# Attention masks and a triangle made by GpSimd instead of loaded, and one weight chunk loaded into an idle buffer

**Profiler page.** The page is one execution under the profiler, slowest core; times in us unless marked ns, Lnnn a source line. Parts: engine busy times, 40 slices in busy tenths (PEclk is TensorE's granted clock), DMA queues, the critical chain, the costliest instruction groups (busy, mean ns, idle before and its releaser), DMA issues.

```text
span 1686.8 us, 26337 instructions
## 1 busy us (share of the span) xinstructions
PE 1671.6 (99%) x9878; PEld 1443.3 (86%) x9878; DVE 1206.8 (72%) x1790; ACT 1035.9 (61%) x1905; POOL 698.7 (41%) x662
## 2 busy tenths in 40 slices
PE   8999999999999999999999999999999999999998
PEld 8968888889968988888888979888898889798886
DVE  7887799958868899857664647666576647476653
ACT  6787766656786766565554657554555536575543
POOL 4154167601255177407650052663066600527630
PEclk9999999999999999999999999999999999999999
DMA  8925586575816675649756626866496665367662
GB/s 243 237 77 175 138 235 177 175 224 155 248 25 201 167 208 164 235 127 256 193 187 213 220 81 177 223 172 225 128 250 186 188 226 197 103 154 213 182 213 75
DMA packets 416354, 306.67 MB, mean 182 GB/s; under 512 B 10179, under 2 KB 369013, under 8 KB 416226
## 3 DMA queue, kind: packets, MB, share of 16 engines
q1 hardware_dynamic: 415536, 304.44, 61.9%
q0 software_dynamic: 688, 0.53, 0.1%
q10 hardware_dynamic: 2, 0.00, 0.0%
HBM read 303.89 MB, written 1.05 MB: 181 GB/s over the span
## 4 chain that ended last, share of the span: by engine, by line
PE 91%; DVE 2%; DMA 2%; ACT 2%; POOL 1%; issue 1%; SPq 1%; DVEq 0%; ACTq 0%; POOLq 0%
PE bank L1587 31%; PE bank L1592 15%; PE bank L1703 9%; PE bank L1705 9%; PE bank L1704 9%; PE bank L1666 3%; PE bank L1655 3%; PE bank L1663 3%; DMA raw<-in_w_in 2%; DVE whl L1019 1%; PE bank L1636 1%; PE bank L1909 1%; PE bank L1585 1%; PE bank L1878 1%; PE bank L1586 1%; PE bank L1591 1%
## 5 line engine op out<-in xcount | busy, mean ns | idle before, releaser
L1019 DVE TENSOR_TENSOR whl<-raw,whl 128x1024 fp32r<-128x1024 f32 (+2 forms) x572 | 740.9, 1318 | 175.3 <-ACT whl L616 170.9
L616 ACT ACTIVATE whl<-raw 128x1024 fp32r<-128x1024 f32 (+2 forms) x572 | 581.7, 1039 | 165.0 <-PE bank L1705 101.8
L1587 PE MATMUL bank<-hsA,whl 128*128 128x512 f32 x2112 | 668.5, 396 | 0.0
L1592 PEld LDWEIGHTS bank<-hsA,whl 128*128 128x128 f32 x2112 | 396.8, 188 | 92.5
L1592 PE MATMUL bank<-hsA,whl 128*128 128x256 f32 x2112 | 415.2, 278 | 0.0
L1587 PEld LDWEIGHTS bank<-hsA,whl 128*128 128x128 f32 x2112 | 324.4, 189 | 2.7 <-issue 2.3
L616 ACT ACTIVATE low<-bank 128x256 f32<-128x256 f32 (+1 forms) x356 | 133.3, 379 | 256.4 <-PE bank L1587 236.8
L1447 POOL TENSOR_TENSOR HB<-CB,UB 128x256 f32<-128x256 f32 x88 | 123.7, 1405 | 335.6 <-ACT CB L619 335.0
L1703 PE MATMUL bank<-whl,hid 128*128 128x512 f32 x528 | 205.9, 390 | 0.0
L1705 PE MATMUL bank<-whl,hid 128*128 128x512 f32 x528 | 205.4, 389 | 0.0
L1704 PE MATMUL bank<-whl,hid 128*128 128x512 f32 x528 | 205.4, 389 | 0.0
(11 more groups left out here) (233 smaller groups left out, 2344.9 us busy)
## 6 DMA issues: line engine op xcount, KB each, us to landing
raw<-in_ffn_w_up SPq DMA_DIRECT2D x176, 512.0 KB, 5.3
raw<-in_ffn_w_down SPq DMA_DIRECT2D x120, 512.0 KB, 4.6
raw<-in_w_in SPq DMA_DIRECT2D x96, 512.0 KB, 6.7
raw<-in_ffn_w_gate SPq DMA_DIRECT2D x88, 512.0 KB, 4.1
raw<-in_w_out SPq DMA_DIRECT2D x32, 512.0 KB, 4.7
raw<-in_ffn_w_down SPq DMA_DIRECT2D x24, 256.0 KB, 3.1
G<-in_norm_g SPq DMA_DIRECT2D x12, 512.0 KB, 7.2
raw<-in_cmp_w SPq DMA_DIRECT2D x8, 512.0 KB, 7.2
```

The source lines that it names most:

```text
L616: return nc.scalar.activation(out_, in_, func, **kw)
L1019: v.tensor_tensor(lo, w_, hi, ALU.subtract).then_inc(wlo_ready, 1)
L1587: return mm(out_[:, 0:2 * n], whi[slot][:, at:at + P], rhs[:, 0:2 * n], start=x == 0, stop=False, **g32)
L1592: return mm(out_[:, n:2 * n], wlo[slot][:, at:at + P], rhs[:, 0:n], start=False, stop=False, **g32)
```

**Timings so far.**

- time, median of 3 runs (lowest to highest): 1688.62 us (1687.73 to 1688.71)
- time of the profiled execution: 1688.7 us
- its span, first to last instruction: 1686.8 us
- PE, DVE, ACT, POOL busy: 99%, 72%, 61%, 41%
- loads from HBM: 303.89 MB, 181 GB/s over the span

**Reference program.**

```python
def hybrid_layer(x, ...):                        # first block, twice
    u = rms_norm(x, attn_pre_gain) @ w_in        # 1024 x 4120 columns: q, k, v, gates
    o_a = swa_sink_attention(qa, ka, va, sinks)  # masked: rel >= 0 and rel < 128
    kc = compress(kcb, cmp_pos_emb[0], cmp_w1[0], ...)   # cmp_w1[0]: 2048 x 128 weights
    vc = compress(vcb, cmp_pos_emb[1], cmp_w1[1], ...)
    o_b = nsa_attention(...)                     # causal masks
    x = x + rms_norm(mixed @ w_out, ...)
    x = x + rms_norm(conv_ffn(...), ...)

log_keep = where(mask, log_sigmoid(-z), 0)       # second block, stick-breaking attention
between = cumsum(log_keep, reverse=True) - log_keep      # done as a product with a triangle
```

**Change tried.** Three things change. The constants `ntri`, `mask_a` and `mask_c` move behind the loaded part of `const`, and POOL computes them from the loaded `stick` with four tensor_scalar and a memset of 128x128 each, placed after its 20 small DMAs and ahead of its cosine operations. PE and DVE wait for these five (`masks_ready`) at the places where they waited for the load of the masks. The load of 768 columns, 393 KB, goes.

The weights of the first compression (chunk 10), in both layers of the first block, go to `spare`, which lies over three slots of `PB` and half of `PT`, not to a slot of `raw`. SP issues this load directly after that of panel 4, in the first layer after waiting for `tables_ready` and `rows_t`, in the second for the end of the last product of the layer before. The raw slot that chunk 10 had is passed over: chunk 13 waits for chunk 7.

```diff
-CONST = {"ident": 128, "ntri": 128, "stick": 128, "mask_a": 256, "mask_c": 256,
-         "mask_cmp": 32, "count": 32, "width": 2, "freq": 1, "sign": 1, "fold": 2 * N_CMP, "heads": 8}
+CONST = {"ident": 128, "stick": 128, "mask_cmp": 32, "count": 32, "width": 2, "freq": 1, "sign": 1, "fold": 2 * N_CMP, "heads": 8,
+         "ntri": 128, "mask_a": 256, "mask_c": 256}
+MADE = ("ntri", "mask_a", "mask_c")
 CONST_AT, _n = {}, 0
 for _k, _w in CONST.items():
     CONST_AT[_k] = (_n, _w)
     _n += _w
 CONST_COLS = _n
+LOADED_COLS = CONST_AT[MADE[0]][0]
 
 
 def host_constants():
 
-    c = np.zeros((P, CONST_COLS), np.float32)
+    c = np.zeros((P, LOADED_COLS), np.float32)
 
     def put(name, a):
         at, w = CONST_AT[name]
         c[:, at:at + w] = np.asarray(a, np.float32).reshape(P, w)
...
-    put("ntri", np.where(i[:, None] >= i[None, :], -1.0, 0.0))
     put("stick", np.where(i[:, None] < i[None, :], 0.0, NEG))
-    tri = np.where(i[None, :] <= i[:, None], 0.0, NEG)
-    put("mask_a", np.concatenate([np.where(i[None, :] > i[:, None], 0.0, NEG), tri], 1))
-    put("mask_c", np.concatenate([np.zeros((P, P)), tri], 1))
...
+    def before_in_slot(self, c):
+        while c >= RAW:
+            c -= RAW
+            if self.loads[c] != (0, 0):
+                return c
+        return None
+
...
             p["early"].append(self.wide(2))
             if j < 2:
                 p["cmp"].append(self.wide(1))
+                if j == 0:
+                    self.loads[p["cmp"][0][0]] = (0, 0)
...
     w[0] = rows_at
+    spare = sb("spare", [P, CH], at=rows_at + 2 * 512 * 4)[0]
     rows = ws("rows", [P, 6, P])
     posi = ws("posi", [P, S], I32)
     ang = ws("ang", [P, 6, S])
...
+    SPARE = [p["cmp"][0][0] for p in PLAN.one]
+
+    def raw_of(c):
+
+        return spare[:, :] if c in SPARE else raw[:, c % RAW, :]
+
     def slot_free(eng, c):
 
         if c >= RING:
...
 
         def load(c, pieces):
 
-            if c >= RAW:
-                sp.wait_ge(wlo_ready, 2 * (c - RAW) + 2)
+            if PLAN.before_in_slot(c) is not None:
+                sp.wait_ge(wlo_ready, 2 * PLAN.before_in_slot(c) + 2)
             for n, (dst, src) in enumerate(pieces):
                 sp.dma_start(dst, src).then_inc((landed if n < PLAN.loads[c][0] else rest_landed)[c % RAW], 16)
 
...
-        at = CONST_AT["mask_cmp"][0]
         sp.dma_start(X[:, 0, :], a["x"][0, 0:P, :]).then_inc(x_in[0], 16)
         sp.dma_start(const[:, 0:P], a["const"][:, 0:P]).then_inc(ident_in, 16)
         sp.dma_start(X[:, 1, :], a["x"][0, P:2 * P, :]).then_inc(x_in[1], 16)
...
                     load(c, [(d[:, x:x + 4], v[:, x:x + 4]) for x in (0, 4)])
                 else:
                     panel(c, w_, (0, 256, None, 1280, 768, 1024)[s])
+                if s == 4:
+                    if L == 0:
+                        sp.wait_ge(tables_ready, 1)
+                        sp.wait_ge(rows_t, 1)
+                    else:
+                        sp.wait_ge(pass_done, STAGES[n - 1]["last"][1])
+                    v = a["cmp_w1"][L, 0].rearrange("(k p) n -> p k n", p=P)
+                    d = spare[:, :].rearrange("p (k n) -> p k n", n=P)
+                    for x in range(2):
+                        sp.dma_start(d[:, 8 * x:8 * x + 8], v[:, 8 * x:8 * x + 8]).then_inc(spare_landed[x], 16)
                 if c == 1:
                     sp.dma_start(posi[:, :], a["positions"][0:1, :].broadcast_to([P, S])).then_inc(consts_in, 16)
-                    sp.dma_start(const[:, at:], a["const"][:, at:]).then_inc(consts_in, 16)
-                    sp.dma_start(const[:, P:at], a["const"][:, P:at]).then_inc(masks_in, 16)
+                    sp.dma_start(const[:, P:LOADED_COLS], a["const"][:, P:]).then_inc(consts_in, 16)
             for j in range(EARLY):
                 gate(L, j, p["early"][j][0])
                 if j < 2:
                     c = p["cmp"][j][0]
                     v = a["cmp_w1"][L, j].rearrange("(k p) n -> p k n", p=P)
                     d = raw[:, c % RAW, :].rearrange("p (k n) -> p k n", n=P)
-                    load(c, [(d[:, x:x + 8], v[:, x:x + 8]) for x in (0, 8)])
+                    if j:
+                        load(c, [(d[:, x:x + 8], v[:, x:x + 8]) for x in (0, 8)])
...
             while cut[0] < min(2 * c + part + 1, 2 * PLAN.chunks):
                 c_, part_ = cut[0] // 2, cut[0] % 2
                 cut[0] += 1
-                if part_ == 0:
+                if c_ in SPARE:
+                    act.wait_ge(spare_landed[part_], 16 * (SPARE.index(c_) + 1))
+                    slot_free(act, c_)
+                elif part_ == 0:
                     act.wait_ge(landed[c_ % RAW], PLAN.landed(c_))
                     slot_free(act, c_)
                 elif PLAN.loads[c_][1]:
...
                 if c_ in PLAN.turned:
                     f(neighbours(whi[c_ % RING][:, x:y]), halves(raw[:, c_ % RAW, x:y]), ACT.Copy).then_inc(whi_ready, 1)
                 else:
-                    f(whi[c_ % RING][:, x:y], raw[:, c_ % RAW, x:y], ACT.Copy).then_inc(whi_ready, 1)
+                    f(whi[c_ % RING][:, x:y], raw_of(c_)[:, x:y], ACT.Copy).then_inc(whi_ready, 1)
 
...
                 cut[0] += 1
                 dve.wait_ge(whi_ready, cut[0])
                 x, y = parts(c_)[part_]
-                w_, hi, lo = raw[:, c_ % RAW, x:y], whi[c_ % RING][:, x:y].bitcast(F32), wlo[c_ % RING][:, x:y]
+                w_, hi, lo = raw_of(c_)[:, x:y], whi[c_ % RING][:, x:y].bitcast(F32), wlo[c_ % RING][:, x:y]
                 if c_ in PLAN.turned:
                     w_, hi, lo = halves(w_), neighbours(hi), neighbours(lo)
                 v.tensor_tensor(lo, w_, hi, ALU.subtract).then_inc(wlo_ready, 1)
...
         for t in range(2):
             tile_sum(t, U1[:, PLACE[t], :])
         split_to(2)
-        dve.wait_ge(masks_in, 16)
+        dve.wait_ge(masks_ready, 5)
         dve.wait_ge(tables_ready, 1)
         seq.link(v.tensor_scalar(sinT[:, :], sinT[:, :], C("sign"), None, ALU.mult))
 
...
             for g in range(4):
                 r = HD * (g % 2)
                 pin(poolw[r:r + HD, l, g // 2, r:r + HD], a["pool_w_2"][l, g], params_in)
+        pool.wait_ge(consts_in, 32)
+        g_.tensor_scalar(C("ntri"), C("stick"), -1.0, None, ALU.max).then_inc(masks_ready, 1)
+        g_.tensor_scalar(C("mask_a")[:, 0:P], C("stick"), 1.0, None, ALU.mult).then_inc(masks_ready, 1)
+        g_.tensor_scalar(C("mask_a")[:, P:2 * P], C("stick"), -1.0, NEG, ALU.mult, ALU.add).then_inc(masks_ready, 1)
+        g_.memset(C("mask_c")[:, 0:P], 0.0).then_inc(masks_ready, 1)
+        g_.tensor_scalar(C("mask_c")[:, P:2 * P], C("stick"), -1.0, NEG, ALU.mult, ALU.add).then_inc(masks_ready, 1)
         pool.wait_ge(tables_ready, 1)
         seq.link(g_.tensor_tensor(cosT[:, :], cosT[:, :], cosT[:, :], ALU.mult))
         seq.link(g_.tensor_scalar(cosT[:, :], cosT[:, :], -2.0, 1.0, ALU.mult, ALU.add))
...
                 elif c >= first:
                     two_tiles(p["in"][c], in_panel)
                 if c == 1 and L == 0:
-                    pe.wait_ge(masks_in, 16)
+                    pe.wait_ge(masks_ready, 5)
                 if c == 2 and L == 0:
                     pe.wait_ge(rows_in, 16 * N_ROWS)
                     for r in range(6):
```

**After the run.** Run time went up by 0.63%.

The changed kernel takes 1699.32 us (median of 5 runs, 1697.90 to 1700.30) against 1688.62 us (5 runs of the kernel before, 1687.12 to 1689.17): ratio 1.0063, 95% interval 1.0052 to 1.0074. It is slower by 10.7 us; 7.4 were forecast. The profiled execution took 1699.44 us, with a span of 1697.7 us, 10.9 more than that of before.

What follows compares the result with a forecast made beforehand. PE was taken to bound the kernel, with no slack for new waits. Masks 5.0, clock 1.4, chunk 5 0.65, old gaps -1.57 and second layer 1.9 made 7.4 us: 1696.1 us, range 1691.5 to 1700.

Steps and rivals of the forecast that it cites:

- The masks, 5.0 us: At PE's first matmul of chunk 2: POOL's mask operations, behind its 20 DMAs, make PE wait 5.0 us.
- Rival 3: At chunk 2: masks ready in time, PE does not wait, loads hidden; -1.57 us, 1687.1 us; chance 0.07.
- rival 4: On POOL: mask operations cost 1.26 us each, masks come 3.1 us later than forecast, 1699.2 us; chance 0.1.
- The clock, 1.4 us: On PE after the mask wait: five idle microseconds lower the clock and cost 1.4 us, bounds 0 and 2.3.
- rival 2: On PE after the mask wait: the clock stays up, sum 6.0 us, 1694.7 us; chance 0.2.
- Chunk 5 in the first layer, 0.65 us: At PE's chunk 5, first layer: SP released late and chunk 10 loaded ahead of it make PE wait 0.65 us.
- The old gaps, -1.57 us: At PE's first-layer compressions: chunks 11 to 14 land sooner, gaps of 0.95 and 0.62 us vanish, -1.57 us.
- The second layer, 1.9 us: At PE's panel 4, second layer: chunk 10's load ahead of chunk 5 delays DVE's sum, PE 1.9 us late.
- ring order: On the DMA queue: engines take descriptors in ring order, so chunk 5 waits for all of chunk 10, 3.35 us.
- a bound for the first layer: At PE's chunk 5, first layer: wait of 2.65 us if a chunk takes 7.9 us like chunk 9, not 5.9.
- sharing for chunk 5: In the second layer: if loads shared engines evenly, half of 3.35 falls on chunk 5, sum 1.7 us smaller.
- Rival 1: Whole kernel: only the masks cost, loads hidden in both layers, 4.8 us, 1693.5 us; chance 0.2.

Runs made afterwards that it cites:

- the last run: The kernel before, masks loaded as before, but chunk 10 goes to the idle buffer, its load issued behind chunk 7 in both layers: 1688.34 us.
- first experiment: The changed kernel with POOL's five mask operations moved ahead of its last 11 parameter DMAs: 1692.58 us, ratio 1.0026.
- second: The changed kernel without its mask part: masks loaded by one DMA of 640 columns, chunk 10 to the idle buffers: 1692.16 us.
- fourth: The changed kernel with 40 matmuls on unread data put in front of PE's wait for the masks: 1695.95 us, ratio 1.0049.
- third experiment: The changed kernel without its buffer part: POOL makes the masks behind its DMAs, chunk 10 loaded in the ring: 1693.54 us.

**Why the prediction was right, and where it was not.**

Its direction and its range (1691.5 to 1700) held; the time was 3.2 us short. By its own steps:

- **The masks, 5.0 us: right.** POOL's DMAs, five operations that take 2.2 us together, then PE: a wait of 4.9 us in the profile. Rival 3 (in time) and rival 4 (dear operations, 1.26 us each) are out: the new rows read 0.30 to 0.65 us. The single durations differ from the 0.50 that was taken, and the sum does not: that part is luck.
- **The clock, 1.4 us: right in kind, 2.0 us in size,** inside its bounds of 0 to 2.3. The experiment with PE kept busy shows that the idle wait is the cause, and rival 2 falls. The Trainium skill ("TensorE: Matmul & The Clock Gate", Part 1: The HAM clock gate) says that idle is the throttled state; the rows agree in mid-kernel, with PEclk 0.50 from 28 to 34. The PEclk of 1.00 on which rival 2 stood could not tell: before the change it reads 1.00 also from 11 to 13 us, where the four products of the earlier trace rows start 0.21 us apart.
- **Chunk 5 in the first layer, 0.65 us: the chain was right, the sum left out a step.** From SP's release to the landing of chunk 5 I had 5.9 + 3.35 = 9.25 us, but counted no time for issuing chunk 10. The row at 38.76 shows 0.99 us for it, and chunk 5, issued at 39.80, is copied at 49.05, 9.25 us later. The release was 1.5 us later than forecast (chunk 2 began 0.5 later, 0.6 are clock, the rest lies between the transposes and SP), DVE's split 0.5 us shorter, and PE itself there 1.1 us later; the wait is 1.5.
- **The old gaps, -1.57 us: they went (-1.4), but the reason given is only one of two.** With the masks alone they go as well, because PE comes late enough for the data to be there. The buffer removes them too: in the last run `HE` starts 0.6 us earlier than before and finds its data. In the change either would have done.
- **The second layer, 1.9 us: the failed step.** I reasoned that chunk 10 delays only the chunk issued behind it, chunk 5, and so panel 4; chunk 4, issued 0.96 us ahead of it, was taken to land as before, and the clock behind the wait was put at nothing. The delay of chunk 5 came: its sums were 2.4 us late. But chunk 4's second half took 7.95 us instead of at most 5.9, so PE waited 1.9 us one panel sooner, at panel 3; the clock then fell, which cost another 1.0: 2.9 us to the attention. That the wait at panel 3 reads 1.9, as the forecast for panel 4 did, is chance. The sign stood in the prediction's own rows: chunk 9, with chunk 10 issued behind it, took 7.9 us, and this was used as a bound for the first layer and to weigh sharing for chunk 5, not for chunk 4. The prediction leaned on ring order (the Trainium skill, "DMA: Bandwidth & Descriptors", Queues, rings and completion order). For chunk 5 the rows agree: its halves came 3.1 and 3.7 us later after their issue than before, near the 3.35 us that were taken for the whole of chunk 10. For chunk 4 the rule promises nothing: the same section says that a later descriptor may finish its write before an earlier one. How the engines divided the two loads no run here shows.

Together: 7.4 forecast, -0.1 for the masks, +0.6 clock, +0.8 chunk 5, +0.1 gaps, +1.0 second layer, +0.6 for the later start and +0.4 behind the second layer's attention, which was not looked into: 10.8 of the 10.9 us of the span. Rival 1, that only the masks cost, falls with the buffer alone at 1692.16 us.

**What to carry to other kernels.**

An operation that replaces a load is due when the load was due: look at what stands ahead of it in its engine's order, since here 2.2 us of work behind 20 DMA issues cost 5 us of waiting, 2 us of clock, and through the same semaphore chain a later prefetch. A prefetch into an idle buffer can delay not only the loads behind it but also one issued just ahead of it (0.96 us here); issued behind chunk 7 and not behind chunk 4, the same prefetch cost nothing. A gap that vanishes is a gain only if nothing in front of it became late: count such gaps once, and expect any lateness to swallow them.

**What the hardware showed that was not expected.**

- An idle time of 1.9 us of PE (407.15 to 409.06) was followed by PEclk 0.74, 0.50 and 0.91 in the next three stretches of 2 us, with the fall after PE had started again at full level; waits of 2.15 us (first experiment) and 2.13 us (second) were followed by slow stretches too (PEclk 0.68 and 0.64 from 404 to 408), one of 1.65 us (fourth) by none.
- An idle wait of nearly the same length did not always cost the same clock. In the masks alone (third experiment) PEclk still read 1.00 from 26 to 28, within an idle time of 4.45 us, and was low only when PE was at work again (0.71 from 28 to 30, 0.72 from 30 to 34); chunk 2 and the transposes lost 1.5 us by it, where the change lost 2.0 after 4.73 us.
- POOL's tensor_scalar of 128x128 took 0.30 us in its two-constant form and 0.65 us in two others while DVE stood idle. In the first experiment, where DVE was at work for most of the time, two of the four took longer (1.06 and 0.98 us); the third of them reads

```profile
22.20 0.98 POOL L1494 TENSOR_SCALAR const<-const 128x128 f32<-128x128 f32 x1
```

which is 0.98 us where the change has 0.30 at 29.05. Whether DVE's work is the cause was not tried.
